# A hybrid attention and gating block on eight cores: dependences of V, head loads, and the order of the gating stage

### What does this kernel compute?

```python
h = rmsnorm(x, norm1_g)
q, k, v, f_logit, u, sv, gates = split(h @ w_in)
y_a = forgetting_attention(q, k, v, log_sigmoid(f_logit + b_f)) @ w_a   # 8 heads x 64, causal
y_b = spatial_gating(gelu(u), gelu(sv), ...) @ w_b
g_a, g_b = split(gates)
x = x + (sigmoid(g_a) * y_a + sigmoid(g_b) * y_b) @ w_o
x = x + square(relu(rmsnorm(x, norm2_g) @ w_up)) @ w_down
return rmsnorm(x, normf_g)

def spatial_gating(u, v, ln_g, ln_b, w_s, b_s):     # windows of 128 rows, 8 groups
    v = layernorm(v, ln_g, ln_b)
    mixed[b, n, i, g, c] = sum_j masked_w[g, i, j] * v[b, n, j, g, c] + b_s[g, i]
    return u * mixed
```

### Which lines change?

V is tracked by its 32 blocks alone: the attention's second product no longer names VPo. The head loads are issued two heads ahead, behind the last scores of the head whose buffers they take. The normalisation of the second group of own rows moves into the prologue, and some projections change their order. The memset of the masked part of wsTb goes from VectorE, right behind its load, to GpSimd, during the last attention group. In the gating stage mixing runs three blocks behind, one multiplication goes to GpSimd, and the last mixings are woven with the first merge units. Slices 0 to 2 get weight buffers of their own, Ws (two of the six column blocks are enough there), and five slices' weights are requested ahead of the stage; Wo is loaded at dc = 3. The merge multiplies in place.

```diff
-        vln = [at("vln%d" % i, 512, BF16, OFF_VP + (24 + i) * KB) for i in range(4)]
-        stmp = [at("stmp%d" % i, 512, F32, OFF_VP + (28 + 2 * i) * KB) for i in range(2)]
+        vln = [at("vln%d" % i, 512, BF16, OFF_T + (6 + i) * KB) for i in range(4)]
+        stmp = [at("stmp0", 512, F32, OFF_AS)]
...
+        Ws = [at("Ws%d" % i, 1024, BF16, OFF_T + 2 * KB * i) for i in range(3)]
...
-                    tt("dve", vln[b4][:], gt[:], lng[:], ALU.mult, [gB, B("lng")], [B("vln%d" % b4)])
+                    tt("pool", vln[b4][:], gt[:], lng[:], ALU.mult, [gB, B("lng")], [B("vln%d" % b4)])
                     vdone.add(b)
-                later(2, nrm)
+                later(4, nrm)
...
         def bundle(dc):
-            ld("pool", Wb[dc % 2][:], wmrg_d[dc], B("Wb%d" % (dc % 2)))
+            if dc < NLG:
+                ld("pool", Ws[dc][:], wmrg_d[dc][:, 0:1024], B("Ws%d" % dc))
+            else:
+                ld("pool", Wb[dc % 2][:], wmrg_d[dc], B("Wb%d" % (dc % 2)))
...
             ld("pool", wsTb[:], wsT_d[:, :], B("wsTb"))
-            memset("dve", wsTb[64:128, :].rearrange("p (g i) -> p g i", i=128)[:, :, 0:64], 0.0, [B("wsTb")], [B("wsTb")])
...
         headload(0)
-        run(kq_q(0, 3, False) + kq_q(1, 1, False) + kq_q(1, 2, False) + kq_q(1, 3, False))
         headload(1)
-        run(weave(kq_q(0, 1, True) + kq_q(0, 2, True) + kq_q(0, 3, True), sq_q(2), 2))
+        run(weave(kq_q(0, 3, False) + kq_q(1, 1, False) + kq_q(1, 2, False) + kq_q(1, 3, False), sq_q(2), 1))
+        run(kq_q(0, 1, True) + rms_q(2))
+        run(weave(kq_q(0, 2, True) + kq_q(0, 3, True), stt_q(2), 2))
+        xload(4)
...
             if c == 1:
-                qs += rms_q(o)
...
-                qs += stt_q(o) + ev(lambda: xload(o + 2)) + sq_q(e)
...
+                qs += weave(kq_q(o, 0, False) + kq_q(o, 0, True), sq_q(e), 2)
+                qs += f_q(o) + rms_q(e)
+                qs += weave(v_q(o, 0) + kq_q(o, 1, False), stt_q(e), 2)
...
                 if dc == 0:
+                    qs += ev(lambda: memset("pool", wsTb[64:128, :].rearrange("p (g i) -> p g i", i=128)[:, :, 0:64], 0.0, [B("wsTb")], [B("wsTb")]))
...
-                   first and i == 0, last and i == len(tot) - 1, [B("VP%d" % j), B("VPo"), B("PT%d" % (k % 3))], [PB[yb]])
+                   first and i == 0, last and i == len(tot) - 1, [B("VP%d" % j), B("PT%d" % (k % 3))], [PB[yb]])
...
-            if gi == 1 and n >= 1 and n + 1 < 4 * NH:
...
-                headload(n + 1)
...
                 emit_S(k + 2)
+                n2 = steps[k + 2][0] + 2
+                if steps[k + 2][3] and n2 < 4 * NH:
...
+                    headload(n2)
...
-        bundle(0)
-        bundle(1)
+        for dc in range(NLG + 2):
+            bundle(dc)
         run(ev(bias2))
         for b in range(16):
             run(sv_q(b) + u_q(b))
             if b >= 3 and b % 4 == 3:
-                run(mix_q(b - 3) + (mix_q(b - 2)))
...
+                run(mix_q(b - 3))
+            elif b >= 4 and b % 4 < 3:
+                run(mix_q(b // 4 * 4 - 3 + b % 4))
+        def merge_unit(dc, I):
+            st_ = dc < NLG
+            wt, wB = (Ws[dc], B("Ws%d" % dc)) if st_ else (Wb[dc % 2], B("Wb%d" % (dc % 2)))
...
+        merge_unit(0, 0)
+        merge_unit(0, 1)
+        run(mix_q(13) + mix_q(14))
+        merge_unit(0, 2)
+        run(mix_q(15))
+        merge_unit(1, 0)
+        merge_unit(1, 1)
+        merge_unit(1, 2)
+        merge_unit(0, 3)
+        merge_unit(1, 3)
+        for dc in range(2, 8):
+            if dc == 3:
                 for i in range(2):
                     ld("pool", Wo[:, i * 4096:(i + 1) * 4096], wo_d[i], B("Wo%d" % i))
             for I in range(4):
+                merge_unit(dc, I)
-            if dc + 2 < 8:
+            if dc >= NLG and dc + 2 < 8:
                 bundle(dc + 2)
```

More of the change, by code:

```diff
@@ L320, in build @@
                 reg("mg%d_%d" % (dc, I), [(OFF_MG + (dc * T + I * 512) * 2, 1024)])
-        sig = [[at("sig%d%d" % (i, j), 512, F32, OFF_VP + (16 + 4 * i + 2 * j) * KB) for j in range(2)] for i in range(2)]
-        m1 = [[at("m1%d%d" % (i, j), 512, F32, OFF_VP + (24 + 4 * i + 2 * j) * KB) for j in range(2)] for i in range(2)]
+        sig = [[at("sig%d%d" % (i, j), 512, F32, OFF_VP + (16 + (8 + 4 * i + 2 * j) % 16) * KB) for j in range(2)] for i in range(4)]
         xres = [at("xres%d" % i, 512, F32, OFF_XR + 2 * KB * i if i < 3 else OFF_T + 2 * KB * (i - 2)) for i in range(7)]
@@ L693, in q @@
                 vl, vB = vln[b % 4], B("vln%d" % (b % 4))
-                i2 = b % 2
+                i2 = 0
                 for g in range(8):
@@ L715, in bundle @@
         def bundle(dc):
-            ld("pool", Wb[dc % 2][:], wmrg_d[dc], B("Wb%d" % (dc % 2)))
+            if dc < NLG:
+                ld("pool", Ws[dc][:], wmrg_d[dc][:, 0:1024], B("Ws%d" % dc))
+            else:
+                ld("pool", Wb[dc % 2][:], wmrg_d[dc], B("Wb%d" % (dc % 2)))
+        NLG = 3
         def weave(qs, pieces, per):
@@ L777, in chunk_list @@
             if c == 1:
-                qs += rms_q(o)
-                qs += weave(rms_q(o)[:0], [], 1)
-                qs += stt_q(o) + ev(lambda: xload(o + 2)) + sq_q(e)
-                qs += f_q(o) + kq_q(o, 0, False)
-                qs += rms_q(e)
-                qs += weave(kq_q(o, 0, True) + kq_q(o, 1, False), stt_q(e), 2)
+                qs += weave(kq_q(o, 0, False) + kq_q(o, 0, True), sq_q(e), 2)
+                qs += f_q(o) + rms_q(e)
+                qs += weave(v_q(o, 0) + kq_q(o, 1, False), stt_q(e), 2)
                 qs += ev(lambda: xload(e + 2))
             else:
-                qs += kq_q(o, 0, False)
+                qs += kq_q(o, 0, False) + v_q(o, 0)
             qs += f_q(e)
             qs += kq_q(e, 0, False)
-            qs += v_q(o, 0)
+            qs += v_q(o, 1)
             qs += fin_tot(c)
-            qs += v_q(o, 1)
+            qs += v_q(o, 2)
             qs += fin_cum(c)
-            qs += v_q(o, 2)
             qs += v_q(o, 3)
+            qs += kq_q(o, 1, False) if c > 1 else []
             for kind in range(3):
@@ L799, in chunk_list @@
             qs += [("ready", c)]
-            if c > 1:
-                qs += kq_q(o, 1, False)
             t1 = kq_q(e, 1, False) + kq_q(o, 1, True) + [("pair", (c, 1))]
@@ L810, in chunk_list @@
                 qs += [("pair", (c, 2))]
-                qs += weave(f_q(o + 2) + kq_q(o, 3, False) + kq_q(e, 3, False), sq_q(e + 2), 2)
+                qs += weave(kq_q(o, 3, False) + kq_q(e, 3, False), sq_q(e + 2), 2) + f_q(o + 2)
                 qs += rms_q(e + 2)
@@ L820, in chunk_list @@
             return qs
-        NLG = 3
         def lg_list():
@@ L959, in build @@
                 emit_S(k + 2)
+                n2 = steps[k + 2][0] + 2
+                if steps[k + 2][3] and n2 < 4 * NH:
+                    In, hn = divmod(n2, NH)
+                    if In > 0:
+                        ensure(("ready", In))
+                        if hn >= 2:
+                            ensure(("pair", (In, hn // 2)))
+                    headload(n2)
             emit_PV(k)
@@ new lines, in build @@
+        mk_ = [0]
+        def merge_unit(dc, I):
+            st_ = dc < NLG
+            wt, wB = (Ws[dc], B("Ws%d" % dc)) if st_ else (Wb[dc % 2], B("Wb%d" % (dc % 2)))
+            p0 = 4 * (mk_[0] % 2)
+            k2 = mk_[0] % 4
+            mk_[0] += 1
+            if not st_:
+                for j in range(2):
+                    for kc in range(8):
+                        mm(ps(p0 + 2 + j), wt[:, 1024 + j * 1024 + kc * 128:1024 + j * 1024 + (kc + 1) * 128], hown[:, kc * T + I * 512:kc * T + (I + 1) * 512],
+                           kc == 0, kc == 7, [wB, B("ho%d_%d" % (kc, I))], [PB[p0 + 2 + j]])
+            for kc in range(4):
+                mm(ps(p0), wt[:, kc * 128:(kc + 1) * 128], yaT[:, kc * T + I * 512:kc * T + (I + 1) * 512], kc == 0, kc == 3,
+                   [wB, B("ya%d_%d" % (kc, I))], [PB[p0]])
+            for kc in range(4):
+                mm(ps(p0 + 1), wt[:, 512 + kc * 128:512 + (kc + 1) * 128], uT[:, kc * T + I * 512:kc * T + (I + 1) * 512], kc == 0, kc == 3,
+                   [wB] + [B("uT%d_%d" % (I, q_)) for q_ in range(4)], [PB[p0 + 1]])
+            for j in range(2):
+                li = (dc * 4 + I) * 2 + j
+                if st_:
+                    act(sig[k2][j][:], lg[li][:], AF.Sigmoid, [B("lg%d" % li)], [B("sig%d%d" % (k2, j))])
+                else:
+                    act(sig[k2][j][:], ps(p0 + 2 + j), AF.Sigmoid, [PB[p0 + 2 + j]], [B("sig%d%d" % (k2, j))])
+            for j in range(2):
+                tt("dve", sig[k2][j][:], sig[k2][j][:], ps(p0 + j), ALU.mult, [B("sig%d%d" % (k2, j)), PB[p0 + j]], [B("sig%d%d" % (k2, j))])
+            tt("pool", mergedT[:, dc * T + I * 512:dc * T + (I + 1) * 512], sig[k2][0][:], sig[k2][1][:], ALU.add,
+               [B("sig%d0" % k2), B("sig%d1" % k2)], [B("mg%d_%d" % (dc, I))])
```

### Where does the old version spend its time?

One profiled execution on the slowest core, in us unless ns is written; L12 is line 12 of the kernel. 1 busy time (PEld: TensorE's weight loads), 2 busy tenths in 40 slices (PEclk: granted clock), 3 DMA queues, 4 the chain that ended last, 5 costly groups with the idle time before them and its releaser, 6 DMA issues.

```text
span 1283.2 us, 22306 instructions; the slowest of 8 cores (1270.4 to 1283.2 us)
## 1 busy us (share of the span) xinstructions
PE 1156.4 (90%) x7624; PEld 567.4 (44%) x7624; DVE 510.9 (40%) x895; ACT 505.3 (39%) x692; POOL 221.2 (17%) x251
## 2 busy tenths in 40 slices
PE   4877868998899999996599999999999999999994
PEld 1334434555555555442244444444444444444441
DVE  3544433442221111477322237633433433433456
ACT  3232534786788888422212234311111111112253
POOL 3000000000000000011412210323233233333220
PEclk9888978999999999997799999999999999999997
DMA  8832341121132611200831155303123030321024
GB/s 194 211 109 88 105 121 31 54 55 39 43 86 59 124 42 26 47 1 1 134 83 29 25 83 189 66 1 66 19 49 64 3 66 1 66 37 30 1 82 181
DMA packets 33678, 86.99 MB, mean 68 GB/s; under 512 B 5392, under 2 KB 13680, under 8 KB 30032
## 3 DMA queue, kind: packets, MB, share of 16 engines
q0 software_dynamic: 9776, 47.44, 18.6%
q1 hardware_dynamic: 23504, 38.10, 10.1%
q10 hardware_dynamic: 288, 0.03, 0.0%
HBM read 103.02 MB, written 13.17 MB: 91 GB/s over the span
## 4 chain that ended last, share of the span: by engine, by line
PE 78%; DVE 7%; DMA 5%; issue 4%; ACT 4%; POOL 1%; SPq 1%; DVEq 0%; ACTq 0%; POOLq 0%
PE pss L359 78%; ACT PT L363 2%; DMA Wb<-wmrg 2%; DVE VP L381 1%; DMA QpT<-scrq 1%; DVE hprev L377 1%; DVE hown L377 1%; DMA xbuf<-xown 1%; DVE st L663 1%; DMA wsTb<-wsT 1%; ACT sq L363 1%; DVE stmp L371 1%; POOL rsv L371 1%; DVE g L374 1%; DVE ostg L377 0%
## 5 line engine op out<-in xcount | busy, mean ns | idle before, releaser
L363 ACT ACTIVATE PT<-pss 128x1024 bf16<-128x1024 f32 (+1 forms) x288 | 270.8, 974 | 153.1 <-PE pss L359 152.6
L371 DVE TENSOR_TENSOR x1T<-pss,x1T 128x512 f32<-128x512 f32 x256 | 176.0, 690 | 249.4 <-PE pss L359 226.4
L359 PE MATMUL pss<-aT,fdn 128*128 128x512 bf16 x1024 | 226.7, 379 | 0.6 <-DVE x1T L371 0.6
L359 PE MATMUL pss<-h2T,fup 128*128 128x512 bf16 x1024 | 226.2, 379 | 0.0
L363 ACT ACTIVATE rl<-pss 128x512 f32<-128x512 f32 x128 | 76.3, 597 | 333.3 <-PE pss L359 327.7
L359 PE MATMUL pss<-QpT,KpT 86*128 86x512 bf16 (+3 forms) x640 | 169.9, 352 | 16.4 <-ACT PT L363 8.2
L371 POOL TENSOR_TENSOR aT<-rl 128x512 bf16<-128x512 f32 x128 | 134.2, 1049 | 264.8 <-ACT rl L363 251.4
L359 PEld LDWEIGHTS pss<-aT,fdn 128*128 128x128 bf16 x1024 | 100.1, 98 | 122.0 <-issue 1.9
L359 PEld LDWEIGHTS pss<-h2T,fup 128*128 128x128 bf16 x1024 | 100.3, 98 | 120.8
L359 PE MATMUL pss<-VP,PT 128*128 128x65 bf16 x2176 | 114.6, 195 | 29.8 <-DVE yst L371 15.1
L359 PEld LDWEIGHTS pss<-VP,PT 128*128 128x128 bf16 x2176 | 100.6, 98 | 87.6 <-issue 43.7
(11 more groups left out here) (119 smaller groups left out, 996.3 us busy)
## 6 DMA issues: line engine op xcount, KB each, us to landing
xbuf<-xprev POOLq DMA_DIRECT2D x16, 512.0 KB, 9.0
xres<-xown SPq DMA_DIRECT2D x32, 256.0 KB, 5.4
fup<-w_up POOLq DMA_DIRECT2D x8, 1024.0 KB, 9.3
fdn<-w_down POOLq DMA_DIRECT2D x8, 1024.0 KB, 9.4
out<-ostg SPq DMA_DIRECT2D x32, 256.0 KB, 2.5
xbuf<-xown POOLq DMA_DIRECT2D x12, 512.0 KB, 6.6
Wb<-wmrg POOLq DMA_DIRECT2D x8, 768.0 KB, 8.5
scrt<-kst SPq DMA_DIRECT2D x32, 128.0 KB, 2.3
```

Source lines behind the costliest of these rows:

```text
L359: S.op("pe", lambda e, a=(out, lhsT, rhs, start, stop): e.matmul(a[0], a[1], a[2], start=a[3], stop=a[4]), r, w)
L363: S.op("act", lambda e, a=(out, in_, func, scale): e.activation(out=a[0], in_=a[1], func=a[2], scale=a[3]), r, w)
L371: S.op(eng, lambda e, a=(out, in0, in1, op): e.tensor_tensor(a[0], a[1], a[2], a[3]), r, w)
```

### What were the times without the change?

| | before |
|---|---|
| times of 3 runs, us | 1286.22, 1313.31, 1463.97 |
| profiled execution: its own time / span of its slowest core, us | 1284.68 / 1283.2 |
| spans of the eight cores, us | 1270.4 to 1283.2 |
| granted TensorE clock, mean by core | 0.957 to 0.963 |
| busy, share of the span: TensorE, VectorE, ScalarE, GpSimd | 90%, 40%, 39%, 17% |
| TensorE busy, 0 to 800 us, 800 to 1280 us | 691.8 us of 800, 464.6 us of 480 |

### What happened to the run time?

Faster: a run takes 6.0% less time than it did.

| | before | after |
|---|---|---|
| times, us | 1286.22, 1287.51, 1313.31, 1463.97 | 1203.93, 1205.61, 1205.65, 1220.85 |
| ratio after / before, 95% interval | | 0.9395 (0.9266 to 0.9524) |
| profiled execution: time / span, us | 1284.68 / 1283.2 | 1203.93 / 1202.4 |

The change makes the kernel 6% faster. The first starts of five kinds of matrix products mark off six stretches that both kernels have, here on the slowest core of the profiled execution.

What follows compares the result with a forecast made beforehand. Up to about 660 us TensorE's order of work, its waits for other engines, was taken as the bound, not throughput. Terms 28 + 11 + 10 + 7 + 3 + 6 = 65 us, 50 kept: 1285 to 1235 us, range 1210 to 1268.

Steps and rivals of the forecast that it cites:

- Part returns as other waits: I keep 50: Whole kernel: of the 65 us summed, part returns as other waits in gating and attention; 50 us kept, giving 1235 us.
- Fewer gaps give back some 6 us: First half, two emptiest stretches at granted clock 0.73 and 0.80: fewer gaps should give back some 6 us.
- Gating and merge: Gating and merge: TensorE's waits of 16.5 us for merge weights and 11.4 us for normalised V both go, 28 us.
- The memset of the mixing weights (wsTb): Start and attention: the 11.3 us yst wait is VectorE behind this memset, which waits for its load; moving it gains 11 us.
- V tracked by block: Start and attention: 14.1 us of waits for VP come from all of V being one dependence; 10 us taken off.
- Earlier head loads: Start and attention: issuing the head loads earlier gains 3 us more.
- The early normalisation: Before attention: the 13.6 us for hown contain the second group's normalisation; weaving it into projections gains 7 us.
- The strongest way to slower: SyncE queue: waiting head loads hold back K stores; 24 heads losing 3 us each would end at 1307 us; slower 0.03.

### Why was the prediction right in direction and mechanism, and too small?

The main cause of the measured outcome: up to the merge, TensorE waits far less for other engines and for loads. In the attention of the first three row groups its named waits fell from 48.2 to 13.7 us, in gating with the first merge slices from 30.5 to 3.6 us, and the same products ran at a higher granted clock: TensorE's busy time in the two stretches fell from 264.9 to 249.7 and from 91.6 to 87.7 us. Waits make 61.4 us of the gain and busy time 19.2. Of the latter, about 15 us are the clock, an estimate: by the clock records of the two traces, TensorE's work at the lower level fell from 47.8 to 18.6 us in these stretches, and half of the difference is what the level costs. About 1.7 us are eight products that moved in front of the first stretch; the rest is not placed. Together that is 80.6 us, where the profiled execution gained 80.8.

The forecast was 1235 us, 50 us less than the 1285 of before, in a range from 1210 to 1268; measured were 1205.6 us, just under that range, and a ratio of 0.9395 (0.9266 to 0.9524). Faster was right. Its steps:

- "Part returns as other waits: I keep 50" of the 65 us that the terms add up to. This step failed. New or longer waits made some 6 us (3.6 for sig in gating, 2.4 more for QT in attention), not 15, and the terms themselves were too small: the two stretches gained 80.7 us, and the kernel as a whole 80.8. VectorE, which I feared for, is as full in gating as it was (23.7 of 32 us in its fullest stretch, 23.2 before), but what TensorE mixes there is now three blocks old.
- "Fewer gaps give back some 6 us" of clock. Mis-sized: about 15 us, by the estimate above. I priced it from two of the emptiest stretches alone.
- Gating and merge, 28 us for the merge weights and the normalised V (vln). Right in size: 30.8 us in the stretch, and with the whole stage put back 31.4 us of waits for weights, vln and stmp (a scratch tile of gating) returned and the kernel took 1238.6 us. With the weights alone put back it took 1234.5 us, with 21.7 us of waits for them, so the new order gains little without early weights. The reading of the wait was right in part: I had the weights find their two buffers still in use, but 12.2 of the 16.5 us were for a load that went out with its buffer free and took 23.5 us to land, issued right after 2 MB of output weights (Wo), which the change also moved. No run moves Wo alone.
- The memset of the mixing weights (wsTb), 11 us for a wait put down to yst, an operation on the attention output. Right: put back on VectorE alone it cost 13.0 us of attention; VectorE stood 10.40 us before the memset, and TensorE waited up to 13.5 us for yst, which is recorded behind it.
- V tracked by block, 10 us of 14.1 us of waits for V's casts. Mis-sized: V as one dependence again cost 21.7 us of attention and brought 22 waits, 17.1 us in all. I took off only part of the named waits, and gave no reason.
- Earlier head loads, 3 us. Mis-sized by the largest factor: one head ahead again, attention took 13.2 us longer, with 8.9 us of waits for loads of Q's rows (QpT) in three pieces and half-speed products behind the longest. In the kernel before these waits were 7.0 us, and I took less than half of them.
- The early normalisation, 7 us. Wrong: undone alone it cost 1.3 us, which cannot be told from nothing in the kernel's time. I read the 7.1 us wait for hown, the normalised own rows, as that of the second row group in front of attention; it lies at the start of the kernel, where the first group is normalised, and the change leaves that as it is (a wait of 7.6 us for WV, the weights of the V projection, stands in its place after). The 6.5 us for hown within attention did go, but with the normalisation early TensorE waits longer for hprev, the other half's rows (3.1 against 0.9 us without it), and for QT, the projected Q (2.9 against 0.5).
- The strongest way to slower, head loads that hold back the K stores in the queue of SyncE, did not come: the loads ahead gain 13.2 us.

The four parts of attention, put back one at a time, cost 49.2 us together where the change gained 49.9 there: in this kernel, whose waits lie at different times, the parts add up.

The Trainium skill's page "Perfetto Trace Analysis" says, in its section "Optimization Strategies", that where the matmul engine idles for other engines, those on the critical path are what to work on. This case agrees: with 61.4 us less of TensorE's waits the kernel gained 80.8 us, while no engine's busy time moved by more than 21.1 us (TensorE 1156.4 to 1135.3).

### What carries over to other kernels?

Where one engine bounds a kernel and waits in many places that lie apart, price the change by the sum of the named waits that it takes away, place each of them on the time axis first, and do not discount them without a reason that names the wait to come instead: here most came off whole, with about a quarter more from the clock, and the 6.5 us that others replaced were the exception. Ask of a wait for a load when the load was issued, and what was issued just ahead of it, before you put it down to a buffer in use. Look behind the releaser that a wait names: yst was waited for because a memset that nobody needed yet stood in front of it in an in-order engine. A dependence that covers more than the data (all of V for one block) costs little per wait and much in sum: 22 waits of under 1 us, 17.1 us.

### What did the runs show of the hardware?

A long wait costs more than itself. In the kernel before, behind the 11.29 us wait for yst, four products of 128x512 take 1.90 us at 181 and at 187 us, and 1.03 us again at 191 us (timeline of TensorE: start, length, engine, line, operation):

```profile
180.65 0.60 PE L359 MATMUL pss<-VP,PT 128*128 128x65 bf16 x8 [11.29 <-DVE yst L371]
181.06 1.90 PE L359 MATMUL pss<-hown,WK 128*128 128x512 bf16 x4
...
186.74 1.90 PE L359 MATMUL pss<-hprev,WK 128*128 128x512 bf16 x4
...
191.41 1.03 PE L359 MATMUL pss<-WV,hown 128*128 128x512 bf16 x4
```

In the kernel after, the stretch from 160 to 192 us has no such wait and a granted clock of 1.00, where the kernel before had 0.73 (of its two levels, 1.2 and 2.4 GHz, the lower for part of it). The Trainium skill's page "TensorE: Matmul & The Clock Gate" describes this in its section "HAM oscillation — how this bites in real kernels": a wait for data lets the clock gate throttle, and the next products start at half rate. The traces agree, for a wait on VectorE too.

The multiplication that writes vln takes nearly twice as long on GpSimd, and TensorE does not wait for it there (the tile's rows of the kernel before, then of the kernel after: shortest, median and longest in ns):

```profile
L371 DVE TENSOR_TENSOR vln<-g,lng x16: 691/692/694, 529.9 to 597.3; 128x512 bf16<-128x512 f32 x16
```

```profile
L371 POOL TENSOR_TENSOR vln<-g,lng x16: 1263/1268/1709, 483.2 to 544.3; 128x512 bf16<-128x512 f32 x16
```

1268 against 692 ns is 1.83 times. The Trainium skill's "GPSIMD Engine Reference", section "Elementwise — side-by-side cycle accounting", has 1.96 for a float32 addition and keeps to VectorE for elementwise work as a rule. The factor agrees roughly. The slower engine did no harm here: TensorE waited 11.4 us for vln before and does not wait for it after, when mixing runs three blocks behind. Whether the move itself gained anything is not shown, since it was not tried without the new order.
